# The build-time instruction plan of a streaming encoder layer is given other durations

### What is the reference?

```python
h = rmsnorm(x, norm_g)
z = jnp.einsum('btd,de->bte', h, w_in)                 # 1024 -> 2792 columns
(c_q, c_kv, k_pe, gate_a, q_b, k_b, v_b, q_idx, k_idx, w_idx, gate_b) = jnp.split(z, offs, axis=-1)
...
# group A (8 heads), softmax over chunk-admissible keys
s = (jnp.einsum('bthc,bsc->bhts', q_lat, ckv) + jnp.einsum('bthr,bsr->bhts', q_pe, kpe)) * 96 ** -0.5
o_lat = jnp.einsum('bhts,bsc->bthc', softmax(where(admissible, s, -inf)), ckv)
...
# group B (8 heads, 2 key heads): indexer, top 256, attention over the selected keys
dots = jnp.einsum('bthd,bsd->bths', q_idx, k_idx) * (IDX_DIM ** -0.5)
score = jnp.einsum('bths,bth->bts', jax.nn.relu(dots), w_idx)
_, sel = lax.top_k(where(admissible, score, -inf), 256)
logits = jnp.einsum('btkgd,btjkd->btkgj', qg, k[sel]) * 64 ** -0.5 + bias
o_b = jnp.einsum('btkgj,btjkd->btkgd', softmax(logits), v[sel])
...
mix = jnp.concatenate([o_a * silu(gate_a), o_b * silu(gate_b)], axis=-1)
y = rmsnorm(x + jnp.einsum('bte,ed->btd', mix, w_out), final_norm_g)
```

### What does the change do?

It replaces numbers that only `plan` and the target times read: the rate at which TensorE takes columns (`PE_RATE`, which also sets the length of each stage's targets through `length`), and most of the durations in `parts`. No instruction, buffer or wait condition is edited. What can come out otherwise is the order of the steps on each engine and the PSUM bank that a projection step or a dot uses, with the waits that follow from both.

```diff
--- before.py
+++ after.py
@@ -18,7 +18,7 @@
 NITER = 19
 TOPK = 256
 NT = 16
-PE_RATE = 2100.0
+PE_RATE = 2390.0
 STAGE = 1.25
 NBLK = 33
 
@@ -299,40 +299,40 @@
             return {"PE": cols / PE_RATE}
         if k == "c":
             name, i = s_[1:]
-            e = {"x0": {"ACT": 1.3}, "x1": {"DVE": 0.3, "POOL": 0.9}, "x2": {"DVE": 0.8}, "hT": {"ACT": 1.1}, "g0a": {"ACT": 1.1},
-                 "g0b": {"DVE": 0.4, "POOL": 0.9}, "g0c": {"DVE": 2.6, "POOL": 0.8, "SP": 0.2}, "g1a": {"ACT": 0.6}, "g1b": {"DVE": 0.75},
-                 "g5a": {"ACT": 0.6}, "g5b": {"DVE": 0.75}, "g2": {"ACT": 0.62}, "g3": {"ACT": 0.8, "POOL": 1.2, "SP": 0.3},
-                 "g4": {"ACT": 0.62}, "kT": {"DVE": 1.1}, "ql0": {"ACT": 0.6}, "ql1": {"DVE": 0.75}, "qpe": {"DVE": 1.8},
-                 "qp": {"DVE": 0.75}, "qb": {"ACT": 1.15}, "qi": {"DVE": 0.9}, "oT": {"ACT": 1.1}, "uv": {"DVE": 0.75}, "mT": {"ACT": 1.1},
-                 "y0": {"DVE": 0.75}, "y1": {"DVE": 0.75}, "ya": {"ACT": 1.3}, "yb": {"DVE": 0.3, "POOL": 0.9}, "yc": {"DVE": 1.4, "SP": 0.1},
-                 "sob": {"DVE": 0.75}}[name]
+            e = {"x0": {"ACT": 1.04}, "x1": {"DVE": 0.15, "POOL": 0.65}, "x2": {"DVE": 0.66}, "hT": {"ACT": 0.9}, "g0a": {"ACT": 0.62},
+                 "g0b": {"DVE": 0.25, "POOL": 0.65}, "g0c": {"DVE": 2.1, "POOL": 0.6, "SP": 0.2}, "g1a": {"ACT": 0.48}, "g1b": {"DVE": 0.6},
+                 "g5a": {"ACT": 0.48}, "g5b": {"DVE": 0.6}, "g2": {"ACT": 0.48}, "g3": {"ACT": 0.75, "POOL": 0.9, "SP": 0.3},
+                 "g4": {"ACT": 0.48}, "kT": {"DVE": 0.7}, "ql0": {"ACT": 0.48}, "ql1": {"DVE": 0.6}, "qpe": {"DVE": 2.1},
+                 "qp": {"DVE": 0.6}, "qb": {"ACT": 1.17}, "qi": {"DVE": 0.88}, "oT": {"ACT": 0.9}, "uv": {"DVE": 0.6}, "mT": {"ACT": 0.9},
+                 "y0": {"DVE": 0.6}, "y1": {"DVE": 0.6}, "ya": {"ACT": 1.04}, "yb": {"DVE": 0.15, "POOL": 0.65}, "yc": {"DVE": 1.2, "SP": 0.1},
+                 "sob": {"DVE": 0.6}}[name]
             if name == "g3" and has_idx(i):
                 e = dict(e, DVE=0.5)
             return e
         if k == "D":
             return {"PE": width(s_[1:]) / PE_RATE + 0.02}
         if k == "R":
-            return {"ACT": 0.14 + width(s_[1:]) / 1100.0}
+            return {"ACT": 0.145 + width(s_[1:]) / 1200.0}
         if k == "A":
-            return {"DVE": 0.22 + width(s_[1:]) / 960.0}
+            return {"DVE": (0.13 if s_[3] else -0.1) + width(s_[1:]) / 960.0 if width(s_[1:]) > 256 else 0.4}
         if k == "bb":
             return {"DVE": 1.0 + bis_split(s_[1])[0] / 900.0, "POOL": 0.9}
         if k == "bc":
             n, m, nd = bis_split(s_[2])
             if s_[2] == S:
                 return {"DVE": 0.3 + nd / 960.0, "ACT": 0.45 + m / 1200.0}
-            return {"ACT": 0.4 + n / 1200.0} if counters(*s_[1:]) == ("ACT",) else {"DVE": 0.2 + n / 960.0}
+            return {"ACT": 0.28 + n / 1200.0} if counters(*s_[1:]) == ("ACT",) else {"DVE": 0.13 + n / 957.0}
         if k == "mask":
             return {"DVE": 0.3 + bis_split(s_[1])[0] / 1900.0}
         if k == "qk":
             u = s_[1:]
             f = unit_info(u)
             return {"PE": 512.0 * ((2 if u[1] == "m" else 1) + (1 if f["mask"] else 0) + (1 if f["bias"] is not None else 0)) / PE_RATE,
-                    "ACT": 0.57}
+                    "ACT": 0.48}
         if k == "pv":
-            return {"PE": (516 if s_[2] == "m" else 400) / PE_RATE}
+            return {"PE": 0.222 if s_[2] == "m" else 0.12}
         if k == "bu":
-            return {"DVE": 0.9 if s_[2] == S else 0.65} if updater(*s_[1:]) == "DVE" else {"POOL": 0.9}
+            return {"DVE": 0.93 if s_[2] == S else 0.62} if updater(*s_[1:]) == "DVE" else {"POOL": 0.75}
         return {"bw": {"DVE": 0.6}, "mfin": {"DVE": 2.2}, "dfin": {"DVE": 2.2}, "x": {"SP": 0.1}, "y": {"SP": 0.1},
                 "kidx": {"SP": 0.2, "POOL": 1.2, "PE": 0.25, "DVE": 0.6}, "wout": {"SP": 0.2, "POOL": 1.4}, "bias": {"SP": 0.2, "DVE": 1.3},
                 "load": {"SP": 0.4}}[k]
```

### What does the profiler show before the change?

The page is one execution under the profiler, slowest core; times in us unless marked ns, Lnnn a source line. Parts: engine busy times, 40 slices in busy tenths (PEclk is TensorE's granted clock), DMA queues, the critical chain, the costliest instruction groups (busy, mean ns, idle before and its releaser), DMA issues.

```text
span 1396.4 us, 27783 instructions; the slowest of 8 cores (1385.5 to 1396.4 us)
## 1 busy us (share of the span) xinstructions
PE 1003.8 (72%) x7908; PEld 537.0 (38%) x7908; DVE 922.5 (66%) x2232; ACT 964.7 (69%) x1688; POOL 316.4 (23%) x768
## 2 busy tenths in 40 slices
PE   3066530199989877887877878887778887978666
PEld 3032210177765443443434443434344343433322
DVE  1556687633336777777777787778777787777541
ACT  2044447555555776776878879798979899798864
POOL 2373210055521222222122212211121111120100
PEclk9567555599999987999989999999989999999989
DMA  8733110186612111101101010101010101000000
GB/s 219 254 115 98 39 50 0 55 265 197 197 56 76 69 38 53 48 9 51 39 15 52 6 51 1 53 4 51 2 53 2 46 9 46 8 16 2 15 1 15
DMA packets 61716, 83.10 MB, mean 60 GB/s; under 512 B 19200, under 2 KB 39424, under 8 KB 61568
## 3 DMA queue, kind: packets, MB, share of 16 engines
q1 hardware_dynamic: 61568, 81.33, 18.5%
HBM read 68.15 MB, written 13.09 MB: 58 GB/s over the span
## 4 chain that ended last, share of the span: by engine, by line
PE 43%; ACT 17%; issue 16%; DVE 14%; DMA 4%; POOL 3%; SPq 2%; DVEq 1%; ACTq 0%; POOLq 0%
PE psx L780 7%; ACT sb_mb L1650 6%; ACT sb_P L1658 5%; PE psx L976 4%; PE psx L978 3%; ACT sb_rr L1637 3%; DVE sb_sc L1330 3%; PE psx L874 3%; PE psx L1030 3%; PE psx L1023 3%; PE psx L895 3%; DMA sb_cf<-w_in 2%; PE psx L966 2%; PE psx L967 2%; DVE sb_mb L1388 2%
## 5 line engine op out<-in xcount | busy, mean ns | idle before, releaser
L1658 ACT ACTIVATE sb_P<-psx 128x512 bf16<-128x512 f32 x676 | 403.0, 605 | 155.1 <-PE psx L952 57.2
L1388 DVE TENSOR_SCALAR_CACHE_REDUCE sb_mb<-sb_sc,sb_bis 128x1664 bf16<-128x1664 f32 (+13 forms) x159 | 243.8, 1533 | 90.2 <-POOL sb_bis L1768 87.1
L1637 ACT ACTIVATE sb_rr<-psx,sb_wabs 128x512 f32<-128x512 f32 (+4 forms) x376 | 241.5, 647 | 69.5 <-DVE sb_sc L1330 29.9
L1330 DVE SCALAR_TENSOR_TENSOR sb_sc<-sb_rr,sb_wsgn,sb_sc 128x512 f32<-128x512 f32 (+4 forms) x329 | 227.4, 691 | 51.7 <-ACT sb_rr L1637 42.1
L1650 ACT ACTIVATE sb_mb<-sb_sc,sb_bis 128x2464 bf16<-128x2464 f32 (+14 forms) x145 | 210.0, 1448 | 40.3 <-DVE sb_bis L1406 32.0
L780 PE MATMUL psx<-sb_w_in_b,sb_hT 128*128 128x512 bf16 (+2 forms) x800 | 181.7, 374 | 15.4 <-ACT sb_hT L1554 3.0
L895 PE MATMUL psx<-sb_KT,sb_qiT 128*128 128x512 bf16 (+3 forms) x304 | 111.5, 368 | 48.4 <-ACT sb_rr L1637 37.0
L1023 PE MATMUL psx<-sb_KA_ckv,sb_P 128*128 128x129 bf16 x1088 | 108.4, 225 | 44.0 <-ACT sb_P L1658 40.5
L1023 PEld LDWEIGHTS psx<-sb_KA_ckv,sb_P 128*128 128x128 bf16 x1088 | 76.6, 100 | 117.4 <-issue 97.1
L1762 POOL TENSOR_TENSOR sb_bis<-sb_bis,sb_wid 128x1 f32<-128x1 f32 x126 | 49.1, 390 | 307.1 <-DVE sb_bis L1406 307.0
L976 PE MATMUL psx<-sb_qbT,sb_KT 128*128 128x512 bf16 x272 | 110.0, 404 | 7.3 <-DVE sb_mb L1415 5.9
(11 more groups left out here) (236 smaller groups left out, 1832.0 us busy)
## 6 DMA issues: line engine op xcount, KB each, us to landing
sb_xb<-xp SPq DMA_DIRECT2D x32, 512.0 KB, 4.3
y_p<-sb_xb SPq DMA_DIRECT2D x16, 512.0 KB, 2.6
sb_sc<-w_in SPq DMA_DIRECT2D x12, 512.0 KB, 7.5
sb_cf<-c_kidx SPq DMA_DIRECT2D x32, 128.0 KB, 2.2
sb_cf<-c_ckv SPq DMA_DIRECT2D x16, 256.0 KB, 3.0
sb_cf<-c_k SPq DMA_DIRECT2D x16, 256.0 KB, 3.9
sb_cf<-c_v SPq DMA_DIRECT2D x16, 256.0 KB, 4.6
sb_sc<-c_ckv SPq DMA_DIRECT2D x16, 256.0 KB, 3.0
```

The source lines that it names most:

```text
L1330: e.scalar_tensor_tensor(out=dst, in0=rr[no % 2][:, 0:n], scalar=wsgn[:, h:h + 1], in1=dst, op0=ALU.mult, op1=ALU.add).then_inc(sig("dve_i ...
L1388: e.tensor_scalar(out=t["mb"][:, 0:nd], in0=t["sc"][:, 0:nd], scalar1=bis[:, 0:1], scalar2=None, op0=ALU.is_ge, op1=ALU.add, accum_out=bis ...
L1637: e.activation(out=rr[no % 2][:, 0:n], in_=w_bank("dot", key)[:, 0:n], func=AF.Relu, scale=wabs[:, h:h + 1]).then_inc(sig("act_idx", "rr", ...
L1658: e.activation(out=Pt[no % 3][0:f["nk"], :], in_=bank(no % 2)[0:f["nk"], :], func=AF.Exp).then_inc(sig("act_att", "P", no), 1)
```

### What were the times without the change?

| | us |
| --- | --- |
| median of three runs | 1397.6 |
| the profiled execution, own time | 1398.01 |
| its span, slowest core (core 3) | 1396.4 |
| spans of the eight cores | 1385.5 to 1396.4 |
| TensorE busy, matmuls (7908) | 1003.8 (72%) |
| ScalarE busy (1688) | 964.7 (69%) |
| VectorE busy (2232) | 922.5 (66%) |
| GpSimd busy (768) | 316.4 (23%) |

### What was expected?

It took ScalarE, with TensorE earlier on, to bound the interleaved stages from 500 to 1300 us. From 1397.6 us, 36 us of idle time won and 14 us lost gave about 1376 us, range 1345 to 1408.

### Faster or slower?

The kernel now needs 0.75% more time.

The kernel with the new durations takes 1409.3 us, where the kernel before takes 1397.8 us beside it: a ratio of 1.0075, with a 95% interval of 1.0062 to 1.0087. It is slower, by about 10.5 us going by the ratio. In some executions the cores of one die are slower at a lower granted clock, whatever the kernel; they are in the medians but not in the ratios, and where a trace has such a die, the cores of the other die stand for all. The profiled execution took 1408.0 us, its span on the slowest core (core 5) is 1406.5 us, and the eight cores span 1397.6 to 1406.5 us, all of them above the 1396.4 us of the slowest core before.

A forecast was written before the change was run, and what follows sets the result against it.

The forecast's parts named there:

- I expect nothing there, nor in the set-up: Sample tile's serial bisection from 130 to 300 us, the set-up and the hand-ordered attention over the caches: no change expected.
- About a quarter of the 143 us comes back, 36 us: Interleaved stages, 500 to 1300 us: TensorE's order matches ScalarE's better, winning back 36 of ScalarE's 143.4 idle us.
- Some new numbers look too small: Plan's durations: exponential 0.48 us against a 609 ns record, four kind-d value matmuls 0.12 us against 0.36 in the chain.
- the term of 14 us: Loss where the plan believes in a result too early and the engine stands in order while other work is ready: 14 us.

### Why was the prediction wrong?

The prediction was a gain of 22 us net, to 1376 us: 36 us of ScalarE's idle time in the stages come back because the plan's durations are now right, and 14 us are lost where new numbers are too small. Measured were 1409.3 us against 1397.8 us, a loss of 10.5 us by the ratio (1.0075, 1.0062 to 1.0087).

1. **The main cause.** The change replaces one greedy order of some thousands of steps by another, and the time of such an order moves with changes that mean nothing by about as much as was measured. With all the old durations and the planned matmul rate raised from 2100 to 2105, the kernel took 1408.3 us, 1.0075 of before, just as the change did. The rate 2095 gave 1.0019; with the new durations the rates 2385, 2390 and 2395 gave 1.0120, 1.0075 and 1.0065. The order of before was the fastest of all eleven that were run, those with part of the change among them, so it was a lucky one: all ten others were slower. By the mean span of the cores the rate 2105 cost 7.4 us (1391.1 to 1398.5) and the change 10.2 (to 1401.3). So scatter can make most of the loss; that it made all that item 2 leaves is likely and not shown.

2. **The part that comes with the new durations each time.** 3.9 us of the loss arise ahead of 200 us, where the prediction said "I expect nothing there, nor in the set-up": that step failed. The new order puts a transpose of indexer keys, whose load is late, ahead of dots whose data were there. TensorE works in order and stood at it for 3.6 to 6.3 us on the eight cores, with three dots done where nine were done before; six relus at 0.85 us, less the 1.7 us by which the stop came to its end earlier, are an estimate of 3.4 us. Four kernels planned the set-up with all the new durations and the old delays, and in all of them the statistics of the sample tile end at 200.2 to 200.6 us; in the four with the old durations they end at 196.2 to 196.7. With the new durations in this first plan alone, the kernel took 1401.9 us, 1.0028 of before; with them in the plan of the stages alone, 1404.5 us, 1.0048. The two add up to the whole. That the six dots are the cause is argued: with the new numbers of ScalarE, VectorE and GpSimd alone three dots fewer than before were done ahead of the stop, and the statistics ended 0.6 us earlier, not later.

3. **"About a quarter of the 143 us comes back, 36 us"** failed, and it is the largest error of the sum. ScalarE's idle time from 500 to 1300 us went from 143.4 to 150.5 us. The prediction read idle time ahead of an instruction as the result of an order laid out with wrong durations. But with the plan's delays also made longer, as the traces show them (ScalarE's results seen 0.12 us later, VectorE's and TensorE's 0.05 us), the kernel took 1410.2 us. Numbers nearer to the trace did not give a faster kernel. A greedy plan takes the step with the earliest target that is ready, it doesn't look ahead, and it knows neither the late loads nor the clock; that this is why accuracy doesn't pay is argued and not shown.

4. **"Some new numbers look too small"** compared the plan's 0.48 us for an exponential with a record of 609 ns. As the time for which the engine is taken 0.48 is right: exponentials back to back start 0.48 us apart, relus 0.57, as records of neighbours overlap. For the value matmuls it took a piece of 0.36 us of the chain from a place where TensorE had its lower clock (the granted clock of the kernel before was 0.50 from 611 to 612 us); at full clock a group of four of kind d is followed by the next matmul after 0.11 to 0.13 us, as planned. What is too small is the time until others see a result: 0.63 us were planned from the start of an exponential to its value matmul, and the traces have 0.74. But the longer delays, which mend just that, gave 1410.2 us, so the term of 14 us is not borne out. That it had the sign and about the size of what was measured is luck.

5. **Where the stages lost.** Between the masks of tiles 2 and 6 the stages took 205.9 us before and 211.1 us after. In after VectorE's counts waited 23.3 us for the threshold, against 11.6 before. With the old durations and the rate 2105 the same stretch took 210.5 us, with another wait: TensorE stood 14.3 us on the slowest core for the mask at the start of the masked scores, against 2.2 us before. But with the longer delays the counts waited 19.4 us and TensorE 10.1 us, and the stretch took 205.0 us. So neither wait by itself sets the length of the stretch. The granted clock of the stretch was lower in both slower kernels, 0.910 and 0.907 against 0.923 in the mean of the cores. In the kernel before, cores with 10 us more at the lower clock took 2.3 us longer there; at that rate the lower clock is 1.4 of the 5.2 us in after, an estimate. The rest stays open. From mask 11 to mask 15 after gained 2.7 us.

What stays open: whether the new durations have a cost of their own in the stages. From the statistics to the end, means of the cores, the old durations gave 1198.7, 1194.6 and 1201.8 us at the rates 2095, 2100 and 2105, the new ones 1207.5, 1200.9 and 1200.8 at 2385, 2390 and 2395; the means of the two sets differ by 4.7 us where each set alone spreads over about 7. TensorE's new numbers alone (1.0168) and the others alone (1.0067) do not add up to both together (1.0075), so they give no answer. Three rates on each side are too few for it. The new rate also shortens the target times of the stages, and no run changed those alone.

### What carries over to other kernels?

Where a program orders its instructions by a greedy simulation, a better duration may be no more than a new draw: change a number by 0.2% to both sides, time these neighbours, and count only what stands out of their spread; here it was 0.75% for the old numbers. Build several orders and keep the fastest on the chip. It would be worth trying to give the plan the things that stop an in-order engine for microseconds (late loads, the mask that ends a serial chain) before its tenths of a microsecond; no run here did. To see where an order loses, cut the trace by events of the program and not by fixed times: the time of a stretch belonged to its own order here, and the parts added up.

### What did the runs show of the hardware?

- The time from a producer's start to the start of the instruction that waits for it is nearly the same each time, and longer than the engine is taken: 0.74 us from an exponential to its first value matmul (taken 0.48), 0.86 us from a relu of 512 to its sum (0.57), 0.845 us from a sum to the relu that reuses its buffer (0.665). These are medians over the waits of all cores, the same in before and after within 10 ns. From a count on ScalarE over GpSimd's two steps to the next count on VectorE it is at the least 1.30 us beyond the count's own columns.
- A stretch of the program takes the same time within 1.5 us when what lies ahead of it changes, as the two kernels show in which only one of the two plans was made with the new durations.
- Waits of TensorE of 0.9 to 1.5 us close together were followed by matmuls 0.41 to 0.43 us apart in place of 0.22, in the kernel before and with the rate 2105 alike, so a short wait for a mask can cost more than itself.
- In one and the same order, the kernel before, cores whose granted clock was 0.94 between the masks of tiles 2 and 6 took 204.4 to 204.5 us there, and cores at 0.91 took 206.2 to 207.2 us.
